# Sums of squares on one engine, bias matmuls moved up, and five landing slots for the first w_ada loads in a decoder layer

**Profile.** One profiled execution on the slowest core, in us unless ns is written; L12 is line 12 of the kernel. 1 busy time (PEld: TensorE's weight loads), 2 busy tenths in 40 slices (PEclk: granted clock), 3 DMA queues, 4 the chain that ended last, 5 costly groups with the idle time before them and its releaser, 6 DMA issues.

```text
span 417.5 us, 3773 instructions; the slowest of 8 cores (407.3 to 417.5 us)
## 1 busy us (share of the span) xinstructions
PE 303.3 (73%) x1316; PEld 185.5 (44%) x1316; DVE 254.1 (61%) x588; ACT 94.8 (23%) x198; POOL 83.1 (20%) x116
## 2 busy tenths in 40 slices
PE   4599979999999799998799393553624455344744
PEld 2448858867888677635785171110201111010210
DVE  1399596457786669734725694488444965444453
ACT  5342313453333525312210110030000200000002
POOL 3021010101023111000452223331413313223000
PEclk9758878898999989988955798765866856668778
DMA  7999999997899973898299999999999999999981
GB/s 204 318 277 340 291 355 324 283 334 223 293 299 255 303 249 124 279 299 306 89 287 331 339 334 345 332 345 340 341 329 334 338 344 331 348 339 343 338 306 29
DMA packets 18146, 123.36 MB, mean 295 GB/s; under 512 B 2542, under 2 KB 2798, under 8 KB 4432
## 3 DMA queue, kind: packets, MB, share of 16 engines
q0 software_dynamic: 13072, 90.55, 65.2%
q1 hardware_dynamic: 4400, 31.90, 24.1%
q10 hardware_dynamic: 656, 0.69, 0.7%
HBM read 122.84 MB, written 0.29 MB: 295 GB/s over the span
## 4 chain that ended last, share of the span: by engine, by line
DMA 39%; PE 34%; DVE 14%; issue 5%; ACT 4%; POOL 3%; POOLq 0%; DVEq 0%; ACTq 0%
DMA uv_rows<-in_peer_uv,ids 35%; PE ps L1005 5%; PE ps L1007 5%; PE ps L1006 5%; DMA a_raw<-in_w_ada 4%; DVE uv_rows L966 3%; PE ps L1287 3%; PE ps L1114 2%; POOL uv_rows L437 2%; PE ps L1088 2%; PE ps L1124 2%; DVE a_raw L674 2%; PE ps L1197 2%; PE ps L1134 2%; PE ps L1146 1%
## 5 line engine op out<-in xcount | busy, mean ns | idle before, releaser
L1287 PE MATMUL ps<-uv_rows,diag 128*64 128x512 f32 x256 | 91.4, 879 | 87.7 <-DVE diag L978 87.7
L966 DVE CUSTOM_DVE_ANT_0 uv_rows<-uv_rows,ps 128x1024 f32<-128x1024 f32 x64 | 77.4, 1221 | 83.2 <-DMA uv_rows<-in_peer_uv,ids 83.1
L437 POOL DMA_INDIRECT uv_rows<-in_peer_uv,ids x64 | 60.2, 940 | 165.8 <-PE ps L1287 112.4
L1287 PEld LDWEIGHTS ps<-uv_rows,diag 128*64 128x64 f32 x256 | 24.4, 199 | 152.4 <-DVE diag L978 102.7
L674 DVE CUSTOM_DVE_ANT_0 a_raw<-a_raw,silu_row 128x1024 f32<-128x1024 f32 x48 | 57.0, 1220 | 4.5 <-DMA a_raw<-in_w_ada 4.5
L617 ACT ACTIVATE act_sb<-dots 128x4 f32<-128x4 f32 (+2 forms) x19 | 3.9, 205 | 169.0 <-DVE dots L966 169.0
L691 DVE TENSOR_TENSOR w_lo<-w_raw,w_hi 128x1024 fp32r<-128x1024 f32 x16 | 19.5, 1221 | 21.4 <-ACT w_hi L476 21.3
L1247 PEld LDWEIGHTS ps<-h,w_pq 128*128 128x128 f32 x192 | 28.2, 239 | 1.6 <-issue 1.6
L393 POOL DMA_DIRECT2D a_raw<-in_w_ada x16 | 8.8, 549 | 100.1 <-DVE mod_sum L674 100.1
L1247 PE MATMUL ps<-h,w_pq 128*128 128x64 f32 x192 | 28.4, 324 | 0.0
L1005 PE MATMUL ps<-ht_hi,w_hi 128*128 128x512 f32 x64 | 26.3, 411 | 0.0
(11 more groups left out here) (241 smaller groups left out, 395.9 us busy)
## 6 DMA issues: line engine op xcount, KB each, us to landing
a_raw<-in_w_ada POOLq DMA_DIRECT2D x16, 1024.0 KB, 9.0
a_raw<-in_w_ada SPq DMA_DIRECT2D x8, 1024.0 KB, 16.1
w_raw<-in_w_kq SPq DMA_DIRECT2D x8, 1024.0 KB, 11.9
w_pq<-in_w_pq SPq DMA_DIRECT2D x4, 2048.0 KB, 15.2
wo_sb<-in_w_o POOLq DMA_DIRECT2D x4, 1024.0 KB, 14.6
w_raw<-in_w_v SPq DMA_DIRECT2D x3, 1024.0 KB, 17.5
xt<-in_xt_in SPq DMA_DIRECT2D x4, 576.0 KB, 7.7
w_raw<-in_w_v SPq DMA_DIRECT2D x2, 512.0 KB, 14.9
```

Of the source, the lines that this page charges most:

```text
L437: pool.indirect_dma_start(uv_rows[:, n % UV_SLOTS, :], None, peer_uv, bass.IndirectOffsetOnAxis(ap=ids[:, n:n + 1], axis=0)).then_inc(uv_l ...
L966: V.tensor_tensor_reduce(uv_rows[:, slot, 0:D], uv_rows[:, slot, 0:D], ps[:, 5:7, :].rearrange("p a n -> p (a n)"), 1.0, 0.0, ALU.mult, AL ...
L1287: done = mm(ps[half * OWN:(half + 1) * OWN, 0, :], diag[:, g % DIAGS, e, :], uv_rows[:, slot, D + half * HALF:D + (half + 1) * HALF], star ...
```

**Old kernel.**

| | before |
|---|---|
| time, median of 3 | 416.46 us (416.35 to 416.63) |
| the profiled execution | 419.31 us |
| its span, slowest core (6) | 417.5 us |
| spans of the 8 cores | 407.3 to 417.5 us |
| mean granted TensorE clock of the cores | 0.794 to 0.817 |
| busy: PE, DVE, ACT, POOL | 73%, 61%, 23%, 20% |
| DMA over the span | 123.36 MB, 295 GB/s |
| chain that ended last | DMA 39%, PE 34%, DVE 14% |

**Task.**

```python
mod = jax.nn.silu(c) @ w_ada[l] + b_ada[l]            # w_ada: 1024 x 6144
sh1, sc1, gt1, sh2, sc2, gt2 = jnp.split(mod[:, None, :], 6, axis=-1)
h = rmsnorm(x, g_pre_mix[l]) * (1.0 + sc1) + sh1      # mean of squares over D_MODEL = 1024
y = hybrid_mixer(h, w_in[l], ...)                     # proj = h @ w_in; T5 bias: rel_bias[t5_bucket(dist)]
x = x + gt1 * rmsnorm(y, g_post_mix[l])
h = rmsnorm(x, g_pre_ffn[l]) * (1.0 + sc2) + sh2
y = peer_ffn(h, ...)                                  # top-16 of 128 x 128 keys, rows gathered from peer_u, peer_v
x = x + gt2 * rmsnorm(y, g_post_ffn[l])
```

**Modification.** ScalarE takes the silu row after square 3 instead of after square 1. VectorE now adds all eight squares in one running sum, and TensorE takes only that sum (five column blocks). The two T5 bias matmuls go right behind the silu matmul, and ScalarE's copy of their result ahead of the root instead of behind the first high part. The keep-warm matmuls (their result is not used) change from two ahead of the squares and one behind the rms broadcast to four and two. The first eight w_ada loads get five slots instead of three: slots 3 and 4 lie in `v_sb`.

```diff
--- before.py
+++ after.py
@@ -59,7 +59,7 @@
 ADA_UNITS = 24
 LATER_TILES = [4, 3, 3, 4, 4, 4, 5, 5]
 ADA1 = 8
-DVE_SUMMED = 6
+ADA1_SLOTS = 5
 V_SPLITS = KD
 LAST_BANKS = [2, 0, 1, 3, 4, 5, 6, 7]
 
@@ -264,7 +264,7 @@
         fox_loaded = [sem(f"fox_loaded{i}") for i in range(2)]
         xo_loaded, lam_loaded = sem("xo_loaded"), sem("lam_loaded")
         x_loaded = [sem(f"x_loaded{i}") for i in range(4)]
-        a_loaded = [sem(f"a_loaded{i}") for i in range(A_SLOTS)]
+        a_loaded = [sem(f"a_loaded{i}") for i in range(ADA1_SLOTS)]
         a2_loaded = [sem(f"a2_loaded{i}") for i in range(A_SLOTS)]
         w_loaded = [sem(f"w_loaded{i}") for i in range(W_SLOTS)]
         wo_loaded = [sem(f"wo_loaded{i}") for i in range(4)]
@@ -302,6 +302,16 @@
         gate2_spread_ready, gate2_mm, gate2_ready = sem("gate2_spread_ready"), sem("gate2_mm"), sem("gate2_ready")
         out_sq, out_sum_mm, out_inv, out_rstd, out_ready, out_stored = (sem(n) for n in ("out_sq", "out_sum_mm", "out_inv", "out_rstd", "out_ready", "out_stored"))
 
+        def ada_slot(a):
+
+            if a < ADA1:
+                slot = a % ADA1_SLOTS
+                if slot >= A_SLOTS:
+                    return v_sb[:, 2 * (slot - A_SLOTS):2 * (slot - A_SLOTS) + 2, :].rearrange("p a d -> p (a d)")
+            else:
+                slot = (a - ADA1) % A_SLOTS
+            return a_raw[:, slot, :]
+
         block = ctx.enter_context(nc.Block())
 
         forget = slice(FOX_HEADS)
@@ -313,9 +323,9 @@
             for i in range(4):
                 sp.dma_start(xt[:, 2 * i:2 * i + 2, :], xt_in[:, 2 * i:2 * i + 2, :]).then_inc(x_loaded[i], 16)
             def load_ada(a):
-                if a >= A_SLOTS:
-                    sp.wait_ge(ada_step, 2 * (a - A_SLOTS + 1))
-                sp.dma_start(a_raw[:, a % A_SLOTS, :], w_ada[a]).then_inc(a_loaded[a % A_SLOTS], 16)
+                if a >= ADA1_SLOTS:
+                    sp.wait_ge(ada_step, 2 * (a - ADA1_SLOTS + 1))
+                sp.dma_start(ada_slot(a), w_ada[a]).then_inc(a_loaded[a % ADA1_SLOTS], 16)
 
             def load_w(w):
                 if w >= W_SLOTS:
@@ -390,7 +400,7 @@
             def load_ada(a):
 
                 pool.wait_ge(ada_step, 2 * (a - A_SLOTS + 1))
-                pool.dma_start(a_raw[:, a % A_SLOTS, :], w_ada[a]).then_inc(a2_loaded[a % A_SLOTS], 16)
+                pool.dma_start(ada_slot(a), w_ada[a]).then_inc(a2_loaded[(a - ADA1) % A_SLOTS], 16)
 
             for a in range(ADA1, ADA1 + A_SLOTS):
                 load_ada(a)
@@ -452,15 +462,18 @@
                 if k % 2 == 0:
                     act.wait_ge(x_loaded[k // 2], 16)
                 if k >= SQ_SLOTS:
-                    act.wait_ge(sq_used, k - SQ_SLOTS + 1 if k < SQ_SLOTS + 2 else k - SQ_SLOTS - 1)
+                    act.wait_ge(sq_used, 1 if k < SQ_SLOTS + 2 else k - SQ_SLOTS)
                 act.activation(sq[:, k % SQ_SLOTS, :], xt[:, k, :], ACT.Square).then_inc(sq_ready, 1)
-                if k == 1:
+                if k == 3:
                     act.wait_ge(silu_mm, 1)
                     act.activation(silu_row[:, :], ps[:, 3:5, :].rearrange("p a n -> p (a n)"), ACT.Copy).then_inc(silu_row_ready, 1)
             act.dma_start(wfl_sb[:, :, :], w_fl).then_inc(wfl_loaded, 16)
             act.dma_start(lam_row[:, :, :], bass.AP(lams.tensor, 0, [[0, P], [64, 4], [1, 64]])).then_inc(lam_loaded, 16)
             act.dma_start(xo[:, :], xo_in).then_inc(xo_loaded, 16)
             act.dma_start(keys_sb[:, :, :], keys).then_inc(keys_loaded, 16)
+            act.wait_ge(bias_mm, 1)
+            act.activation(bias_row[:, 0:HALF], ps[0:N_DIFF, 5, :], ACT.Copy)
+            act.activation(bias_row[:, HALF:BIAS_LEN], ps[0:N_DIFF, 6, 0:BIAS_LEN - HALF], ACT.Copy).then_inc(bias_row_ready, 1)
             act.wait_ge(rms_ready, 1)
             act.activation(rms[:, :], rms[:, :], ACT.Sqrt).then_inc(rstd_ready, 1)
 
@@ -484,10 +497,6 @@
                     split_hi(k)
                 act.wait_ge(x_normed, k + 1)
                 act.activation(ht_hi[:, k, :], xt[:, k, 0:T], ACT.Identity, bias=mod[:, 0, k:k + 1]).then_inc(ht_hi_done, 1)
-                if k == 0:
-                    act.wait_ge(bias_mm, 1)
-                    act.activation(bias_row[:, 0:HALF], ps[0:N_DIFF, 5, :], ACT.Copy)
-                    act.activation(bias_row[:, HALF:BIAS_LEN], ps[0:N_DIFF, 6, 0:BIAS_LEN - HALF], ACT.Copy).then_inc(bias_row_ready, 1)
                 act.activation(h_own[:, k, :], xt[:, k, T:XC], ACT.Identity, bias=mod[:, 0, k:k + 1]).then_inc(own_ready, 1)
             act.wait_ge(wfl_loaded, 16)
             act.wait_ge(wfl_clear, 1)
@@ -649,15 +658,13 @@
                             silu_c[:, 0, :].unsqueeze(2).to_broadcast([P, KD, P]), ALU.mult).then_inc(silu_spread_ready, 1)
             steps.count(V.tensor_scalar(scale_1[:, :], vec[:, B_ADA + KD:B_ADA + 2 * KD], 1.0, None, ALU.add))
 
-            for k in range(2, DVE_SUMMED):
+            dve.wait_ge(sq_ready, 2)
+            V.tensor_tensor(sq_sum[:, 1, :], sq[:, 0, :], sq[:, 1, :], ALU.add).then_inc(sq_used, 1)
+            for k in range(2, KD):
 
                 dve.wait_ge(sq_ready, k + 1)
-                if k >= 4:
-                    dve.wait_ge(sq_used, k - 3)
-                last_sum = sq[:, k - 2, :] if k < 4 else sq_sum[:, k % 2, :]
-                V.tensor_tensor(sq_sum[:, k % 2, :], last_sum, sq[:, k % SQ_SLOTS, :], ALU.add).then_inc(sq_used, 1)
-            dve.wait_ge(sq_used, DVE_SUMMED - 2)
-            V.tensor_tensor(sq_sum[:, 0, :], sq_sum[:, 0, :], sq_sum[:, 1, :], ALU.add).then_inc(sq_used, 1)
+                dve.wait_ge(sq_used, k - 1)
+                V.tensor_tensor(sq_sum[:, k % 2, :], sq_sum[:, (k + 1) % 2, :], sq[:, k % SQ_SLOTS, :], ALU.add).then_inc(sq_used, 1)
 
             ada_n = [0]
 
@@ -665,12 +672,13 @@
 
                 n = ada_n[0]
                 a = n // 2
-                slot = a % A_SLOTS
                 at = n % 2 * KD + a if a < ADA1 else n
                 if n % 2 == 0:
-                    loaded, first = (a_loaded, slot) if a < ADA1 else (a2_loaded, ADA1 + (slot - ADA1) % A_SLOTS)
-                    dve.wait_ge(loaded[slot], 16 * ((a - first) // A_SLOTS + 1))
-                tile = a_raw[:, slot, (n % 2) * D:(n % 2 + 1) * D]
+                    if a < ADA1:
+                        dve.wait_ge(a_loaded[a % ADA1_SLOTS], 16 * (a // ADA1_SLOTS + 1))
+                    else:
+                        dve.wait_ge(a2_loaded[(a - ADA1) % A_SLOTS], 16 * ((a - ADA1) // A_SLOTS + 1))
+                tile = ada_slot(a)[:, (n % 2) * D:(n % 2 + 1) * D]
                 V.tensor_tensor_reduce(tile, tile, silu_row[:, :], 1.0, 0.0, ALU.mult, ALU.add,
                                        mod_sum[:, at // KD, at % KD:at % KD + 1]).then_inc(ada_step, 1)
                 ada_n[0] += 1
@@ -1012,33 +1020,27 @@
                 done = mm(ps[:, 3 + half, :], ones[:, :], silu_spread[:, 4 * half:4 * half + 4, :].rearrange("p k j -> p (k j)"), start=True, stop=True)
             done.then_inc(silu_mm, 1)
 
-            def keep_warm(times):
+            def keep_warm(times, moving):
 
                 for _ in range(times):
-                    mm(ps[:, 7, :], ones[:, :], silu_spread[:, 0:4, :].rearrange("p k j -> p (k j)"), start=True, stop=True)
-
-            def square_blocks(part, first=False, final=False):
-
-                for n, at in enumerate(NORM_BLOCKS):
-                    done = mm(ps[:, 0, n:n + 1], part[:, at:at + P], ones[:, 0:1], start=(first and n == 0), stop=(final and n == len(NORM_BLOCKS) - 1), skip_group_check=True)
-                return done
-
-            keep_warm(2)
-            pe.wait_ge(sq_used, DVE_SUMMED - 1)
-            square_blocks(sq_sum[:, 0, :], first=True)
-            for k in range(DVE_SUMMED, KD):
-                pe.wait_ge(sq_ready, k + 1)
-                done = square_blocks(sq[:, k % SQ_SLOTS, :], final=(k == KD - 1))
+                    mm(ps[:, 7, :], ones[:, :], moving, start=True, stop=True)
+
+            pe.wait_ge(bias_in_loaded, 32)
+            mm(ps[0:N_DIFF, 5, :], relb[:, :], table_sb[:, 0:HALF], start=True, stop=True)
+            mm(ps[0:N_DIFF, 6, 0:BIAS_LEN - HALF], relb[:, :], table_sb[:, HALF:BIAS_LEN], start=True, stop=True).then_inc(bias_mm, 1)
+
+            keep_warm(4, silu_spread[:, 0:4, :].rearrange("p k j -> p (k j)"))
+            pe.wait_ge(sq_used, KD - 1)
+            for n, at in enumerate(NORM_BLOCKS):
+                done = mm(ps[:, 0, n:n + 1], sq_sum[:, (KD - 1) % 2, at:at + P], ones[:, 0:1], start=True, stop=True)
             done.then_inc(sums_mm, 1)
 
             pe.wait_ge(rms_spread_ready, 1)
             mm(ps[:, 1, :], ones[:, :], rms_spread[:, 0:TT, :].rearrange("p b t -> p (b t)"), start=True, stop=True)
             mm(ps[:, 2, 0:OWN], ones[:, :], rms_spread[:, TT, P - OWN:], start=True, stop=True).then_inc(rms_mm, 1)
 
-            keep_warm(1)
-            pe.wait_ge(bias_in_loaded, 32)
```

(4 more changed lines are left out.)

**Effect.** New time over old: 1.0075, so slower.

| | before | changed |
|---|---|---|
| time, median of 4 | 416.54 us (416.35 to 416.66) | 419.47 us (419.35 to 420.32) |
| ratio, 95% interval | | 1.0075 [1.0058, 1.0092] |
| the profiled execution | 419.31 us | 419.35 us |
| its span, slowest core | 417.5 us (core 6) | 417.5 us (core 1) |
| mean granted TensorE clock of the cores | 0.794 to 0.817 | 0.810 to 0.824 |

The change makes the kernel 2.9 us slower, where 3.7 us faster had been forecast. The profiled execution of before was itself 2.8 us above that kernel's median, so the two spans say nothing of the difference. The stages say more: the first gather goes out at 199.5 us before and at 201.6 us after, on the mean of the cores.

What follows compares the result with a forecast made beforehand. The prediction took a serial chain before the first value matmul, then w_ada loads, and DMA in the gathers as bounds. Gains of 2.5 + 1.5 = 4.0 us, less 0.3 for later loads, gave 412.8 us, range 409.8 to 415.8.

Steps and rivals of the forecast that it cites:

- The head of the kernel gets 2.5 us shorter: Serial chain before the first value matmul: squares end near 17.5 instead of 20.07 us, 2.5 us gained.
- Five slots put the loads in a better order, so that 1.5 of 2.6 us of TensorE's wait come back: Sixth w_ada tile: its load is issued near 21 instead of 33.26 us, giving back 1.5 of TensorE's 2.6 us.
- An earlier start is an earlier end: From value stage to gathers: TensorE nearly always busy, gathers bound by fixed DMA bytes, so the 4.0 us gained reach the end.
- The rival named in the forecast: Value and key stages: extra keep-warm and earlier dense matmuls lower TensorE's clock, 2% of 110 us, 418.7 us; slower given 0.08.

**Why the prediction was wrong.**

**The main cause.** The two bias matmuls feed a small store, the mask loads and two 0.5 MB bias loads on GpSimd's DMA queue. Moving the matmuls up sent that traffic out from 18.4 us instead of 28.9 us, while the first w_ada tiles were still coming in on SyncE's queue. The fourth tile then landed at 42.6 instead of 35.8 us on the mean of the cores. VectorE waited 3.5 to 8.3 us for it on every core, where it had waited 0.9 us at most, and the value stage ended at 84.9 instead of 81.6 us on the mean of the cores. With the loads alone held back to their old place the kernel took 1.0015 [0.9984, 1.0046] of the time before; with the bias matmuls and their copy alone moved up in the old kernel it took 1.0044 [1.0009, 1.0079]; the whole change took 1.0075 [1.0058, 1.0092]. The forecast had no term for this traffic: it priced the moved matmuls by their own 2.3 us on TensorE.

**The head of the kernel gets 2.5 us shorter.** The total was right, its terms were not, so that it came out is in part luck. The first value matmul came at 25.53 instead of 28.25 us on the mean of the cores, 2.7 us earlier. VectorE's running sum was done at 16.1 us and not at 14.0, and the eight keep-warm records took 5.4 to 6.4 us where 4.2 had been put, behind bias matmuls that had waited 0.6 to 2.1 us for their table. So the squares ended at 19.2 us and not at 17.5. That is still 2.0 us earlier than before, for the 20.06 us of the forecast was read on the core where they end first, and the mean of the cores was 21.2. The other 0.7 us came from the shorter way from the squares to the value matmuls, where the forecast had expected nearly nothing.

**Five slots put the loads in a better order, so that 1.5 of 2.6 us of TensorE's wait come back.** This step failed. It looked at w_ada's own queue and not at what the moved matmuls set off on another. Nor did the slots bring the sixth tile sooner: with five slots alone in the old kernel it was issued at 24.8 instead of 34.4 us and landed at 51.2 us in both (means of the cores): nearly the same bytes moved before its landing, 14.5 against 14.3 MB. The wait for it was 3.0 us (3.2 us before).

**What the loads cost.** Between the landings of the second and the fourth tile lay 18.0 us in the changed kernel and 11.6 us with the bias traffic held back, on the mean of the cores (21.2 and 10.6 us on core 1, the largest difference). In that time 5.04 MB moved instead of 3.78 MB; of the 1.26 MB more, 1.0 MB is GpSimd's. At the 328 GB/s of the quiet stretch they are 3.8 us. The other 2.6 us are the rate, 280 GB/s instead of 328. The Trainium skill says in DMA: Bandwidth & Descriptors, section "Queues, rings and completion order", that each DMA engine takes its queues in turn, a packet at a time. The traces agree: on core 1 a tile issued at 8.64 us did not keep ahead of GpSimd's loads issued at 24.41 us, the first of which landed at 39.7 us and the tile at 45.5 us.

**"An earlier start is an earlier end."** This failed too, and is why undoing the harm wins nothing. With the loads at their old place the value matmuls started 3.1 us earlier than before (25.14 instead of 28.25 us), yet the value stage ended at 81.3 us, 0.3 us earlier: VectorE waits for the sixth tile instead. From 55 to 80 us the DMA engines were busy the whole time (share 1.00) and TensorE 22.2 of 25 us, so the stage was bound by its bytes. When the 1.3 MB were kept out of it altogether, TensorE was busy 25.0 of 25 us and the stage ended at 75.9 us at a granted clock of 1.00, and at 80.4 us in another execution at 0.81. The kernel as a whole was slower then (1.0214 [1.003, 1.0398]), since the twelfth w_ada tile, behind the delayed loads in the same queue, cost every core 13.4 to 16.7 us later.

**The rival named in the forecast**, a clock that the change lowers, at 418.7 us, comes near the time but is not what happened. Between 55 and 80 us the granted clock was 0.865 on the mean of the cores, against 0.831 before; over the whole span it was 0.816 against 0.807, and from 80 to 120 us 0.938 against 0.950. It was clearly lower only from 26 to 55 us (0.811 against 0.854), and there TensorE stood waiting for its input: it was busy 20.5 of 29 us, against 26.6 before. What stays of the rival is that the clock counts in full once TensorE is late and has no pause left.

**Open.** The bias part alone cost 0.44%, the whole change 0.75%; the intervals overlap. In the stretch from 55 to 80 us TensorE was busy throughout in both, at a mean granted clock of 0.995 in the first and 0.865 in the second, in series apart from each other, which may be the difference. It was not tried side by side; that a lower clock can cost this much is seen in the two executions of one kernel, also with TensorE busy throughout, whose value stages ended at 75.9 us (clock 1.00) and 80.4 us (0.81).

**What to carry to other kernels.**

Before moving an instruction up, follow what its result releases on every queue: here two matmuls that cost 2 us of an idle engine set off more than a megabyte that was not needed for over 70 us. In this value stage, whose DMA engines were busy throughout before the change, the order of the bytes over all queues decided, and more landing slots did not change it. Holding a load back also holds back what stands behind it in its queue, so a load that can wait belongs on a queue, and at a place, where nothing urgent follows it; no such place was tried here.

**What the runs showed of the hardware.**

- A 1 MB load's shares on the 16 DMA engines land over a longer time when queues compete: on core 1 of the changed kernel the first engine finished the fourth w_ada tile at 38.1 us and the last at 45.5 us, and the semaphore needs all of them. With the traffic held back (core 1) it was 30.6 to 33.8 us. On the mean of the cores it was 5.8 against 3.6 us.
- In the crowded stretch between the second and the fourth tile the 4 KB packets of the bias and mask loads took 78 ns per KB on the mean of the cores (60 to 91), and the 8 KB packets of the w_ada and w_v loads 52 ns. With GpSimd's loads held back the latter took 46 ns per KB.
